# Gated additions by tile, latent products inside the dense stage, and a new order at the seams

## What was changed

- The plan drops the stage that turned the activations for the latent; the latent now takes its place between the turning and the dense stage, and its product is issued inside the dense stage's first unit, tile by tile, in the three split passes with weights of its own (kv_hi, kv_lo).
- The gate's eight weight pieces each get a place (four of them are split in the tail of the dense stage before), and the order is by tile: gates of half 0 for tile 0 and tile 1, half 1 for tile 0, the embedding product of tile 1, half 1 for tile 1. The sigmoid is taken by halves of a tile.
- The first unit of a dense stage does all rounded products of tile 0, then the low activations, then the low weights, and tile 1 afterwards.
- At norms after an output product the remainders of the next weights are made later; the folding of norm and modulation moves from GpSimd (four operations) to VectorE (three).
- The counts of clock-keeping products at the seams are lowered.

```diff
@@ -226,9 +226,7 @@
         plan += [("ln", ("mod", 5))]
         plan += [("ada", l + 1)] if l + 1 < DEPTH else []
     for i in range(DEPTH):
-        if i:
-            plan += [("tr8", "x"), ("kvdown", 0)]
-        plan += [("trs8", "x"), ("ffn", ("ffn1", i)), ("ln", ("half", 0))]
+        plan += [("trs8", "x")] + ([("kvdown", 0)] if i else []) + [("ffn", ("ffn1", i)), ("ln", ("half", 0))]
         plan += [("kvturn", 0), ("tr8", "x"), ("mla", 0), ("out2", ("mla", 0))] if i else \
                 [("trs8", "x"), ("fox", 0), ("out1", ("fox", 0))]
         plan += [("ln", ("plain", 0)), ("trs8", "x"), ("ffn", ("ffn2", i)), ("ln", ("half", 0)),
...
+        l_at = nc.sbuf_base - 4 * 4096
+        KV_COLS = KVLORA + ROPE
+        kv_hi = split_tensor("latent_w_hi", KD * KV_COLS, l_at)
+        kv_lo = [split_tensor("latent_w_lo0", 4 * KV_COLS, l_at + 4 * KD * KV_COLS),
+                 split_tensor("latent_w_lo1", 4 * KV_COLS, arena_at + 4 * 6144)]
+        gate_hi = split_tensor("gate_w_hi", 1024, arena_at + 4 * 4096)
+        gate_lo = split_tensor("gate_w_lo", 1024, arena_at + 4 * 5120)
+
+        def ple_tiles(p):
+
+            return ([*zip(l_hi, l_lo)] + [(gate_hi, gate_lo), (w_hi[3], w_lo[3])]
+                    + [(w_hi[q], w_lo[q]) for q in range(4)])[p]
...
+            def run_ple(n, arg, embeddings, turn):
+
+                def gates(c, t, passes, pieces):
+                    for which in passes:
+                        for q in pieces:
+                            p = 4 * c + q
+                            pe.wait_ge(*((lo_ready, n.lo + p + 1) if which == "weight_low" else (hi_ready, n.lo + p + 1)))
+                            if c == 0 and q % 2 == 0:
+                                if which == "low":
+                                    pe.wait_ge(t_evac, n.tg - 3 + 2 * t + q // 2)
+                                else:
+                                    pe.wait_ge(act_ready, n.act - 4 + 2 * t + q // 2 + 1)
+                            hi, lo = ple_tiles(p)
+                            act = ulv if which == "low" else uhv
+                            w = (lo if which == "weight_low" else hi)[:, :].rearrange("p (k c) -> p k c", k=2)
+                            for kk in range(2):
+                                k = 2 * q + kk
+                                last = mm(ple_bank(n, c, t), act[:, k, tok(t)], w[:, kk, :],
+                                          which == "rounded" and k == 0, which == passes[-1] and k == KD - 1)
                     return last
 
-                if q == 0:
-                    pe.wait_ge(t_evac, n.tg - 3)
-                    part(0, 0)
-                    return
-                part(1, 0)
-                second_half()
-                pe.wait_ge(t_evac, n.tg)
-                for q in range(2):
-                    part(q, 1).then_inc(lin_used, 1)
+                pe.wait_ge(g_read, n.g)
+                gates(0, 0, ("rounded", "low", "weight_low"), (0, 1))
+                pe.wait_ge(ple_turned_read, arg + 1)
+                pe.wait_ge(acc_free, n.free)
+                embeddings(0)
+                turn()
+                for q in (2, 3):
+                    last = gates(0, 0, ("rounded", "low", "weight_low"), (q,))
+                last.then_inc(g_done, 1)
+                for q in range(4):
+                    last = gates(0, 1, ("rounded", "weight_low", "low"), (q,))
+                last.then_inc(g_done, 1)
+                for q in range(4):
+                    last = gates(1, 0, ("rounded", "low", "weight_low"), (q,))
+                last.then_inc(g_done, 1)
+                embeddings(1)
+                for q in range(4):
+                    last = gates(1, 1, ("rounded", "weight_low", "low"), (q,))
+                last.then_inc(g_done, 1)
 
             def open_banks(n):
...
+                def first_pass(t, q, act, weights, start=False, stop=False):
+
+                    w = weights[q][:, :].rearrange("p (k c) -> p k c", k=2)
+                    for kk in range(2):
+                        k = 2 * q + kk
+                        last = mm(G[:, t, :], act[:, k, tok(t)], w[:, kk, :], start and k == 0, stop and k == KD - 1)
+                    return last
+
+                def first_rounded(t, q):
+
+                    if t == 0:
+                        pe.wait_ge(hi_ready, n.lo + q + 1)
+                        if q == 0:
+                            open_g(n.g + 1)
+                    if q % 2 == 0:
+                        pe.wait_ge(act_ready, n.act - 4 + 2 * t + q // 2 + 1)
+                    first_pass(t, q, uhv, w_hi, start=True)
+
+                def first_low(t, q):
+
+                    if q % 2 == 0:
+                        pe.wait_ge(t_evac, n.tg - 3 + 2 * t + q // 2)
+                    return first_pass(t, q, ulv, w_hi, stop=t == 1)
+
+                def first_weight_low(t, q):
+
+                    if t == 0:
+                        pe.wait_ge(lo_ready, n.lo + q + 1)
+                    last = first_pass(t, q, uhv, w_lo, stop=t == 0)
+                    if t == 0 and q == 3:
+                        last.then_inc(g_done, 1)
+
+                def latent_product(t):
+
+                    pe.wait_ge(kv_hi_ready, 2)
+                    pe.wait_ge(kv_lo_ready, 2)
+                    hi = kv_hi[:, :].rearrange("p (k c) -> p k c", k=KD)
+                    for which in range(3):
+                        for k in range(KD):
+                            if k % 4 == 0:
+                                if which == 2:
+                                    pe.wait_ge(t_evac, n.tg - 3 + 2 * t + k // 4)
+                                else:
+                                    pe.wait_ge(act_ready, n.act - 4 + 2 * t + k // 4 + 1)
+                            w = kv_lo[k // 4][:, :].rearrange("p (k c) -> p k c", k=4)[:, k % 4, :] if which == 1 else hi[:, k, :]
+                            last = mm(A[:, t, 0:KV_COLS], (ulv if which == 2 else uhv)[:, k, tok(t)], w,
+                                      which == 0 and k == 0, which == 2 and k == KD - 1)
+                    last.then_inc(kv_done, 1)
+
+                def first_up():
+
+                    if latent:
+                        latent_product(0)
+                    for q in range(4):
+                        first_rounded(0, q)
+                    for q in range(4):
+                        first_low(0, q)
+                    for q in range(0 if latent else 2 if late else 4):
+                        first_weight_low(0, q)
+                    if second_half:
+                        second_half()
+                    if latent:
+                        latent_product(1)
                         for q in range(4):
-                            if t == 0:
-                                pe.wait_ge(lo_ready, up_pieces(c, q) + n.lo)
-                                if q == 0:
-                                    open_g(c * 2 + (n.g + 1))
-                            if q % 2 == 0:
-                                pe.wait_ge(t_evac, n.tg - 3 + 2 * t + q // 2)
-                            last = up_part(j, c, q, t)
-                            if q == 3:
-                                last.then_inc(g_done, 1)
-                            elif t:
-                                last.then_inc(up_used, 1)
-                            if t == 0 and q == 2 and second_half:
-                                second_half()
+                            first_weight_low(0, q)
+                    for q in range(4):
+                        if late and q == 2:
+                            first_weight_low(0, 2)
+                            first_weight_low(0, 3)
+                        first_rounded(1, q)
+                        first_weight_low(1, q)
+                        first_low(1, q).then_inc(g_done if q == 3 else up_used, 1)
...
-                elif kind == "kvdown":
-                    pe.wait_ge(t_evac, n.tg)
-                    wide_ready(n.w)
-                    wv = slot(n.w, KD, KVLORA + ROPE)
-                    pe.wait_ge(acc_free, n.free)
-                    for t in range(T):
-                        for k in range(KD):
-                            last = mm(A[:, t, 0:KVLORA + ROPE], uT[:, k, tok(t)], wv[:, k, :], k == 0, k == KD - 1)
-                        last.then_inc(kv_done, 1)
...
+            def ple_piece(n, p):
+
+                w = n.w + p // 4
+                act.wait_ge((wide_full2 if p % 4 > 1 else wide_full)[w % RW], NEED_WIDE * (w // RW + 1))
+                if p in (4, 5, 6):
+                    act.wait_ge(down_used, n.d)
+                if p == 7:
+                    act.wait_ge(g_done, n.g + 2)
+                nc.scalar.activation(ple_tiles(p)[0][:, :], wide[w % RW][:, p % 4 * 1024:(p % 4 + 1) * 1024], ACT.Copy) \
+                    .then_inc(hi_ready, 1)
...
+                        if plan[index + 1][0] == "kvdown" and i == 1:
+                            act.wait_ge(g_done, n.g)
```

(118 more changed lines are left out.)

97 lines of the change are left out of this document (43 added, 54 removed).

## The program it belongs to

```python
def shared_kv(x, w_down, kv_norm, w_up, cos, sin):
    h = x @ w_down                                  # [256,1024] @ [1024,320]
    c_kv = rms_norm(h[..., :KV_LORA_RANK], kv_norm)
    k_rope = rope(h[..., KV_LORA_RANK:], cos, sin)
...
def post_norm(x, delta, g, b):
    return layer_norm(ALPHA * x + delta, g, b)

def second_block(x, p, ...):
    for i in range(DEPTH):                          # DEPTH = 2
        if i == N_A:                                # N_A = 1
            k_nope, k_rope, v_shared = shared_kv(x, kv_w_down, kv_norm, kv_w_up, cos, sin)
        x = post_norm(x, 0.5 * swiglu(x, ffn1_w_in[i], ffn1_w_out[i]), ln_g[i, 0], ln_b[i, 0])
        mix = fox_mixer(...) if i < N_A else mla_mixer(...)
        x = post_norm(x, mix, ln_g[i, 1], ln_b[i, 1])
        x = post_norm(x, 0.5 * swiglu(x, ffn2_w_in[i], ffn2_w_out[i]), ln_g[i, 2], ln_b[i, 2])
        gate = jax.nn.sigmoid(x @ ple_w_gate[i] + ple_b_gate[i])
        x = post_norm(x, gate * (p[i] @ ple_w_proj[i]), ln_g[i, 3], ln_b[i, 3])
    return x
```

## Baseline

| what | value |
|---|---|
| median of three runs | 2583.55 us |
| the profiled execution's own time | 2577.67 us |
| its span | 2575.9 us |
| TensorE busy | 2448.4 us (95%) |
| weight loads busy | 1942.6 us (75%) |
| VectorE busy | 1705.0 us (66%) |
| ScalarE busy | 1303.3 us (51%) |
| GpSimd busy | 113.5 us (4%) |
| mean granted TensorE clock | 0.988 |
| share of the chain that ended last: TensorE, VectorE, DMA, ScalarE | 83%, 9%, 3%, 3% |

### Its profile

One profiled execution on the slowest core, in us unless ns is written; L12 is line 12 of the kernel. 1 busy time (PEld: TensorE's weight loads), 2 busy tenths in 40 slices (PEclk: granted clock), 3 DMA queues, 4 the chain that ended last, 5 costly groups with the idle time before them and its releaser, 6 DMA issues.

```text
span 2575.9 us, 31571 instructions
## 1 busy us (share of the span) xinstructions
PE 2448.4 (95%) x11660; PEld 1942.6 (75%) x11660; DVE 1705.0 (66%) x1959; ACT 1303.3 (51%) x1658; POOL 113.5 (4%) x125
## 2 busy tenths in 40 slices
PE   7989997989999999999998999999998999999996
PEld 4657875658888888888876888768876887897884
DVE  2575454579999999999986545665455553556455
ACT  2324433338877878878873443544433443443442
POOL 1020001020000000000001000000000000000001
PEclk9999998999999999999998999999999999999998
DMA  9865548739999999999985553365535553336550
GB/s 367 306 217 168 195 186 316 272 99 378 389 336 384 364 322 382 364 329 380 361 304 192 179 196 113 110 210 180 177 119 196 196 172 115 121 124 216 195 179 33
DMA packets 316384, 608.11 MB, mean 236 GB/s; under 512 B 15105, under 2 KB 154401, under 8 KB 309602
## 3 DMA queue, kind: packets, MB, share of 16 engines
q1 hardware_dynamic: 308736, 581.04, 63.5%
q0 software_dynamic: 7248, 24.35, 2.8%
q10 hardware_dynamic: 274, 1.05, 0.1%
HBM read 605.31 MB, written 1.08 MB: 235 GB/s over the span
## 4 chain that ended last, share of the span: by engine, by line
PE 83%; DVE 9%; DMA 3%; ACT 3%; issue 2%; POOL 1%; DVEq 0%; ACTq 0%; SPq 0%
PE G L908 48%; PE A L908 27%; PE TB L908 4%; DMA down<-in_ada_w 1%; PE TB L1239 1%; DVE w_lo L2652 1%; POOL small L2453 1%; PE TB L930 1%; DVE u_lo L2932 1%; PE TB L1346 1%; DVE small L3005 1%; DMA down<-in_moe_w_down 1%; DMA wide<-in_ffn_w_in 1%; DVE l_lo L3285 0%; DVE x_tok L2994 0%
## 5 line engine op out<-in xcount | busy, mean ns | idle before, releaser
L908 PE MATMUL G<-w_hi,u_hi 128*128 128x512 f32 x1584 | 629.5, 397 | 10.1 <-DVE u_lo L2932 4.8
L908 PE MATMUL G<-w_hi,u_lo 128*128 128x512 f32 x1584 | 619.0, 391 | 0.0
L908 PE MATMUL G<-w_lo,u_hi 128*128 128x512 f32 x1584 | 618.8, 391 | 0.0
L2693 DVE TENSOR_TENSOR w_lo<-wide,w_hi 128x1024 fp32r<-128x1024 f32 x352 | 415.4, 1222 | 12.9 <-ACT w_hi L2037 3.7
L2037 ACT ACTIVATE w_hi<-wide 128x1024 fp32r<-128x1024 f32 x352 | 371.3, 1062 | 89.8 <-PE G L908 42.8
L908 PEld LDWEIGHTS G<-w_hi,u_hi 128*128 128x128 f32 x1584 | 298.6, 189 | 74.4 <-DVE w_lo L2652 9.2
L908 PEld LDWEIGHTS G<-w_hi,u_lo 128*128 128x128 f32 x1584 | 298.3, 188 | 64.6
L908 PEld LDWEIGHTS G<-w_lo,u_hi 128*128 128x128 f32 x1584 | 298.8, 189 | 59.7 <-issue 0.2
L908 PE MATMUL A<-w_hi,hidden_hi 128*128 128x512 f32 x772 | 301.4, 390 | 0.0
L908 PE MATMUL A<-w_hi,hidden_lo 128*128 128x512 f32 x772 | 300.7, 389 | 0.0
L908 PE MATMUL A<-w_lo,hidden_hi 128*128 128x512 f32 x772 | 300.5, 389 | 0.0
(11 more groups left out here) (379 smaller groups left out, 3200.8 us busy)
## 6 DMA issues: line engine op xcount, KB each, us to landing
down<-in_moe_w_down SPq DMA_DIRECT2D x176, 512.0 KB, 8.2
wide<-in_ffn_w_in SPq DMA_DIRECT2D x88, 1024.0 KB, 7.6
wide<-in_moe_w_gate SPq DMA_DIRECT2D x160, 512.0 KB, 8.4
wide<-in_moe_w_up SPq DMA_DIRECT2D x160, 512.0 KB, 9.1
down<-in_ffn_w_out SPq DMA_DIRECT2D x44, 1024.0 KB, 8.7
down<-in_ada_w SPq DMA_DIRECT2D x40, 1024.0 KB, 7.0
wide<-in_w_in SPq DMA_DIRECT2D x24, 1024.0 KB, 8.3
wide<-in_fox_w_in SPq DMA_DIRECT2D x12, 1024.0 KB, 5.3
```

What stands on the lines that cost most here:

```text
L908: return nc.tensor.matmul(o, lhsT, rhs, start=start, stop=stop, skip_group_check=True)
L2693: V.tensor_tensor(w_lo[at % RING][:, :], raw_piece(n, at)[0], w_hi[at % RING][:, :].bitcast(F32), ALU.subtract).then_inc(lo_ready, 1)
```

## Measured

New time over old: 0.9838, so faster.

| | before | after |
|---|---|---|
| median | 2581.88 us (4 runs, 2577.95 to 2587.95) | 2541.03 us (4 runs, 2539.88 to 2542.84) |
| after / before | | 0.9838, 95% interval 0.9819 to 0.9857 |
| profiled execution: time, span | 2577.67, 2575.9 us | 2540.61, 2538.8 us |
| TensorE, VectorE, GpSimd busy | 2448.4, 1705.0, 113.5 us | 2426.6, 1698.4, 88.3 us |

A forecast was written before the change was run, and what follows sets the result against it. TensorE is busy 95% of the span, so only seams where a layer norm stands between two products can give time. 7.6 + 17 + 3 = 27.6, rounded to 27: 2583.55 - 27 = 2556.5 us, range 2545 to 2569.

The forecast's parts named there:

- the seams behind the output products: Five dense stages start without waiting for low parts (13.3 us of waits), two remainders leave the norm's path: 3 us saved.
- The end: Kernel's end: tile 0's norm hides behind the last gates; tile 1 starts after about 1.4 us, not 9.1: 7.6 us saved.
- the last gate product would not move: Kernel's end: places for all pieces remove about 3 us, but the second embedding product, 3.43 us, stands ahead of the last gates.
- The middle seam: Last gate product to end of the dense stage's first unit: 42.0 us becomes 25, latent products off the path; 17 us saved.
- two legs: Middle seam: tile 1 normed some 10 us after the gates; its latent products wait for the low parts until about 17.7.
- should fit into its wait: Folding on VectorE was expected to fit into that engine's wait; no gain counted.
- The way to the other side: VectorE limits every seam; two to four us at each of ten eat the gain: about 2588 us; slower 0.02.

## Afterwards

### Why the prediction was right or wrong

The forecast was 2556.5 us (range 2545 to 2569); the median is 2541.03, 41 us under before instead of 27. The direction was right; the size and the range were not, and one term carried the miss: the seams behind the output products gave 16.2 us where 3 had been counted. (The forecast counted from 2583.55 us, a median of three; with a fourth execution it is 2581.88.)

**The end, 7.6 us forecast: right.** The step was that the norm of tile 0 hides behind tile 1's gates, so that only a bias addition and half a sigmoid stand ahead of tile 1. Tile 1's first multiplication, the start of its own norm, comes 1.5 us after the last gate product instead of 9.1, and the end is 7.7 us shorter. With the gate of tile 0 held until all gate products were done, and nothing else edited, the end took 8.6 us more. Right too was that the last gate product would not move: places for all pieces took the idle time out, and the second embedding product took it up.

**The middle seam, 17 us forecast: right in size, with two legs off that cancel.** It was 16.4 us (95.4 to 79.0). The step was that the latent products leave the path by running tile by tile in the dense stage's first unit, which ends 25 us after the last gate product; it ends 25.7 after it (1950.70 less 1925.00). But tile 1 is normed 11.8 us after the gates and not 10: VectorE is still at tile 0's norm when they end, because two remainders of the latent's weights stood ahead of tile 0's gate (2.89 us on the chain), which the forecast did not count. The low parts are ready after 16.9 us and not 17.7. That the sum came out is in part luck. With tile 0's gate held until all gate products were done the seam took 7.5 us more; with tile 1 turned ahead of all products, so that tile 0's latent and first dense products no longer run under the norm, 6.9 more, nearly 2 of it by a lower clock.

**The seams behind the output products, 3 us forecast: the step that failed.** The term was sized by the waits of TensorE for the low parts, 13.3 us in all, and by two remainders that leave the path of the norm. The four seams gave 16.2 us (43.8 to 38.2, 42.7 to 39.6, 35.0 to 31.5, 54.2 to 50.2). The waits for the low parts had no visible part in that: only 4.8 of the 13.3 us stood ahead of a dense stage, and from tile 1's norm to the first down products behind three of these seams the time changed by +1.4, +1.2 and -0.9 us. The main cause is what stood on VectorE ahead of the norm or slowed it: the weight remainders give back 7.4 of the 7.5 us of block 2, the fold on GpSimd 6.4 of the 8.7 us of block 1. Three causes were each undone alone:

- *The fold.* The forecast was that folding on VectorE "should fit into its wait", and no gain was counted for it. It did fit, but its place before had been the cost: while GpSimd ran its four elementwise operations of 2.65 to 3.63 us, VectorE's remainders, 1.22 us each alone, took up to 6.73 us a pair, and the output product waited 5.3 us for them in the two layers. With the fold alone back on GpSimd the kernel took 2549.4 us instead of 2543.5, 3.2 us more in each of block 1's seams. The Trainium skill, "SBUF — State Buffer", section "SBUF: two separate sides", says that the two engines share a pair of ports as an exclusive lock, held for a whole instruction, when VectorE's operation reads two inputs from SBUF and GpSimd's reads SBUF too. The trace agrees for the three GpSimd operations with two inputs: in layer 2 three remainders in a row took 3.40 to 3.43 us, and each ended 1.1 us after one of them. It does not for the first, with one input: of three remainders that ran or began beside it two took 1.2 us and one 2.06. The Trainium skill's "GPSIMD Engine Reference", section "Engine selection", puts elementwise work with two inputs at about half VectorE's speed on GpSimd; here such an operation took 2.65 to 3.26 us beside VectorE's work, against 1.22 on VectorE, somewhat slower than that.
- *The remainders ahead of the norm.* They were named as leaving the path, within the 3 us, without a size of their own. Behind the last output product they waited for a weight transfer of 9.3 us and a rounding, and the norm waited behind them although its input was ready. With them alone back in front the kernel took 2551.3 us, 7.8 more: 3.3 and 4.1 in the two seams of block 2, 1.4 in the first of block 1.
- *The clock-keeping products*, matmuls issued only to keep TensorE's clock up (fills). The description of the change named that their counts fall, and the forecast gave them no term and no reason. With three, four and three of them back ahead of the transposes of three seams (and two behind them in the last) the kernel took 2551.7 us, 8.2 more, and 3.44 us of them stood on the chain at one seam. In the kernel before, the same four products ran from 1705.47 to about 1708.9 us while the norm of tile 0 came in at 1707.9, so they cost about 1 us there: the late norm hid most of them.

The three sum to more than the seams gained (5.9, 7.8 and 8.2 are 21.9 against 16.2) because each hid part of another: as long as the norm is late, the fills are free, and once it is early they are the path. Undoing one in the changed kernel therefore prices it in the new order and not in the old. All three undone at once was not tried, and the new order of the three passes in the first unit was never undone alone.

**The way to the other side did not come about.** VectorE was feared as the limit at every seam, with 2 to 4 us lost at each. Its busy time fell from 1705.0 to 1698.4 us, the dense tails did not grow although they split two more pieces of the gate's weights (13.0 us from the last unit's merged product to the down products, in both), and at the seams it is on the chain as it was before. New waits for it came only in the middle seam: four remainders (4.54 us on the chain) ahead of the low parts, which the forecast had, and the two of the latent's weights (2.89 us), which it had not.

**The range** was some 12 us to either side. The main cause of the miss was not noise: it was a term whose size came from one row of TensorE's waits, which shows what TensorE waited for last and says nothing on what had kept VectorE ahead of it.

### What to carry to other kernels

Look at what stands ahead of a norm in the queue of the engine that makes it, and when each of those things could first run: work for the next stage that waits for a transfer belongs behind it. Compare an operation's duration in one stretch with its mean (3.4 against 1.22 us here) before taking its place as free; the engine beside it may be the cost. When a seam is made shorter, count its fillers again: what was hidden is now the path.

### What the runs showed of the hardware beyond what was expected

The granted clock took back part of what two shorter seams gave. In the stretch from 176 to 192 us it was 1.00 before and is 0.90 after, and around the output product of block 2's first layer 1.00 and 0.89:

```profile
176.00:192.00 16.00, 13.46 (x54) 9.03 (x52) 12.69 (x17) 1.60 (x3) 3.12 (x2) 1.00 0.86 296
```

```profile
176.00:192.00 16.00, 13.36 (x56) 9.72 (x55) 14.75 (x18) 2.25 (x4) 1.52 (x1) 0.90 0.02 4
```

The first fence is before, the second after. A mean of 0.90 over 16 us is about 3 us at the lower of the two levels (0.5 of full speed), 1.6 us of work lost; at both seams the way from tile 1's norm to the first down products grew by about as much (1.4 and 1.2 us). Such dips came at other places in other executions (0.79 in 8 us at 552 and 568 us in some), and may be part of the 1 to 5 us by which stages differed that no edit had touched; that was not isolated. With the fills back the clock in the first of these stretches was 0.94 and in the one after it 0.95 (0.90 and 0.99 without), and 0.89 in both kernels at the other, so fills of this count bought nothing.
